# Trainium2 kernel on 8 cores: the next layer's first steps moved into the last feed-forward group of the layer before, weights loaded by casting transfers, and another order of small operations on ScalarE and VectorE

### What does this kernel compute?

```python
h = rmsnorm(x, norm_mix_pre[l])
p = h @ w_in[l]                                  # 1024 -> 2080
fp, qp, kp, vp, gp, af, ab = jnp.split(p, IN_OFFSETS, axis=-1)   # 512, 256, 256, 512, 512, 16, 16
y_f = fourier_mix(fp)                            # real part of a 2-D DFT over 4096 positions and 128 channels
y_g = gla_bidirectional(...)                     # gated linear attention, chunks, both directions
m = jnp.concatenate([y_f, y_g], axis=-1) @ w_out[l]
x = x + rmsnorm(m, norm_mix_post[l])
h2 = rmsnorm(x, norm_ffn_pre[l])
f = (silu(h2 @ w_ffn_gate[l]) * (h2 @ w_ffn_up[l])) @ w_ffn_down[l]    # 1024 -> 2816 -> 1024
x = x + rmsnorm(f, norm_ffn_post[l])
```

### What was edited?

- Layer border: the barrier between the layers goes. During the last group of layer 0, GpSimd loads the input weights of layer 1 by five casting transfers into SBUF that has come free; VectorE scales them in place between its products (`scale_w`), and TensorE turns and folds the Fourier columns between gate/up products 7 to 15. The first four row blocks of layer 1 are normalised from the residual rows still in SBUF and are transposed during the last down phase; three value projections are put ahead. The same loading is used for layer 0.
- Down phases: on ScalarE both square sums (`sq_x`) stand ahead of the decays; on VectorE scaling (`norm_x`), scans and decay products (`qe`) are in another order.
- Projection tiles: norms are interleaved with the evacuations, key transposes (`keT_a`) stand one product later, and GpSimd computes the previous states (`prevs_a`) behind the stores of queries and keys.
- The small DFT unit "n" of the even half is split in two.

```diff
...
-SEQ = [(r, c, 1) for r in "oe" for c in range(4)] + [("n", 0, 1), ("m", 0, 1)] + [("f", j, hf) for hf in range(2) for j in range(4)] \
-    + [(r, c, 0) for r in "oe" for c in range(4)] + [("n", 0, 0)]
-SEQ_BANK = [2, 3, 0, 1] * 4 + [2, 3, 0, 1, 0, 1, 6, 7, 6, 7, 6]
+SEQ = [(r, c, 1) for r in "oe" for c in range(4)] + [("n", 2, 1), ("m", 0, 1)] + [("f", j, hf) for hf in range(2) for j in range(4)] \
+    + [("o", c, 0) for c in range(4)] + [("n", 0, 0)] + [("e", c, 0) for c in range(4)] + [("n", 1, 0)]
+SEQ_BANK = [2, 3, 0, 1] * 4 + [2, 3, 0, 1, 0, 1, 6, 7, 6, 7, 6, 7]
...
-    a_xt = sp.ring(4, 1024)
-    a_hb = sp.ring(4, 1024, BF16)
-    a_stage = sp.ring(4, 544)
+    winv = sp.bf16(8 * INP).rearrange("p (c n) -> p c n", c=8)
...
-    mz = sp.bf16(4 * 512).rearrange("p (g c) -> p g c", g=4)
-    wfT = sp.bf16(8 * 512).rearrange("p (c n) -> p c n", c=8)
+    mzs = [Space(o, o + 1024).bf16(4 * 512).rearrange("p (g c) -> p g c", g=4) for o in (UT + 4096, WO)]
+    wfTs = [Space(o, o + 2048).bf16(8 * 512).rearrange("p (c n) -> p c n", c=8) for o in (UT + 5120, WO + 2056)]
...
+    def rows(l, t, j):
+        if l == 0 or t > 0:
+            return a_xt[j]
+        return xs[(28 + POS[j]) % 7]
+
+    def normed(l, t, j):
+        if l == 0 or t > 0:
+            return a_hb[j]
+        return e_hT[:, j * 1024:(j + 1) * 1024]
+
+    def down_bank(g, j):
+        return (0, 6, 4, 6)[j] if g == 7 else (0, 6, 6, 4)[j]
...
+        def turn(l, c):
+            w.wait_ge(s_wsc, l, 0, c)
+            if c >= 2:
+                w.wait_ge(*wfT_out(l, c - 2))
+            elif l == 0:
+                w.wait_ge(s_hT, l, 0, 2 + c)
+            tp = bank[c % 2 + (4 if l else 0)].bitcast(BF16)
+            for g in range(4):
+                i = e.transpose(out=tp[:, blk(g)], in_=winv[:, c, blk(g)], identity=identb)
+            i.then_inc(*s_wfT(l, c))
+
+        def fold_w(l, c):
+            w.wait_ge(*wfT_out(l, c))
+            if c >= 2:
+                w.wait_ge(*wz_out(l, c - 2))
+            for g in range(4):
+                i = e.matmul(bank[6 + c % 2], lhsT=wfTs[l > 0][:, c, blk(g)], rhs=mzs[l > 0][:, g, :], start=g == 0, stop=g == 3)
+            i.then_inc(*s_wz(l, c))
...
+                ahead = 3 if l > 0 and t == 0 else 0
+                if ahead:
+                    block(2)
+                    w.wait_ge(s_hT, l, 0, 0)
+                    project_v(0)
+                    project_v(1)
+                    w.wait_ge(s_hT, l, 0, 2)
+                    project_v(2)
+                    w.wait_ge(s_silu, l - 1, 8 * NF - 1)
+                w.wait_ge(s_hT, l, t, 3)
                 block(1)
-                for off in (512, 640, 768, 896):
-                    wide(off, 128)
-                    u += 1
+                for n in range(4):
+                    wide(512 + 128 * n, 128, t * NU + n)
...
-                    if h == 1 and t > 0:
+                    if h == (1 if t == 7 else 2) and t > 0:
                         keT_a(l, t - 1)
...
+                last = g == 7 and l + 1 < DEPTH
+                if last:
+                    transposes(l + 1, 0, 1)
                 down(g, 2)
                 if nxt:
                     turn_h(g + 1, 2)
                     turn_h(g + 1, 3)
+                if last:
+                    transposes(l + 1, 0, 0)
                 down(g, 3)
+                if last:
+                    transposes(l + 1, 0, 2)
+                    transposes(l + 1, 0, 3)
 
             def first_rows():
                 seq_unit(l, 18)
...
+                    if g == 7 and l + 1 < DEPTH:
+                        if 8 <= f < 16:
+                            if f == 8:
+                                w.wait_ge(s_rt1, l, "f", 27)
+                            fold_w(l + 1, f - 8)
+                        if 7 <= f < 15:
+                            if f == 7:
+                                w.wait_ge(s_mz, l + 1)
+                                w.wait_ge(s_rt1, l, "f", 27)
+                            turn(l + 1, f - 7)
...
                     if aft:
                         softplus(l, job_d(g + 2, 0, 0), bank[0])
                     sq_x(g + 1, 0)
-                    if aft:
-                        softplus(l, job_d(g + 2, 0, 1), bank[1])
-                        decays(l, job_d(g + 2, 0, 0))
                     sq_x(g + 1, 1)
                     if aft:
+                        decays(l, job_d(g + 2, 0, 0))
+                        softplus(l, job_d(g + 2, 0, 1), bank[1])
                         decays(l, job_d(g + 2, 0, 1))
+                if g == 7 and l + 1 < DEPTH:
+                    norm_a(l + 1, 0, 1)
                 sq_down(g, 1)
                 if nxt:
                     sq_mix(g + 1, 2)
@@ -1121,12 +1195,21 @@
...
+                if g == 7 and l + 1 < DEPTH:
+                    norm_a(l + 1, 0, 0)
+                    hT_a(l + 1, 0, (1,))
+                    sq_down(g, 2)
+                    norm_a(l + 1, 0, 2)
+                    hT_a(l + 1, 0, (0,))
+                    sq_down(g, 3)
+                    norm_a(l + 1, 0, 3)
+                    hT_a(l + 1, 0, (2, 3))
+                    return
                 sq_down(g, 2)
...
+        def scale_w(l, bi, c):
+            w.wait_ge(s_win[bi], *((l,) if bi < 4 else (l, 1)))
+            e.tensor_scalar(out=wblk(bi, c), in0=wblk(bi, c), scalar1=nwv[:, l, 0, c:c + 1], scalar2=None, op0=ALU.mult).then_inc(*s_wsc(l, bi, c))
+
+        def turned(l, c):
+            w.wait_ge(s_wfT, l, c)
+            e.tensor_copy(out=wfTs[l > 0][:, c, :], in_=bank[c % 2 + (4 if l else 0)].bitcast(BF16)[:, 0:512]).then_inc(*s_wfT_dve(l, c))
+
+        def folded(l, c):
+            w.wait_ge(s_wz, l, c)
+            e.tensor_copy(out=winv[:, c, 0:512], in_=bank[6 + c % 2]).then_inc(*s_wz_dve(l, c))
...
                     add_mix(g + 1, 1)
+                    norm_x(g + 1, 0)
                     if aft:
                         scan(l, job_d(g + 2, 0, 0))
-                    norm_x(g + 1, 0)
-                    if aft:
-                        scan(l, job_d(g + 2, 0, 1))
-                        qe(l, job_d(g + 2, 0, 0))
                     norm_x(g + 1, 1)
                     if aft:
+                        qe(l, job_d(g + 2, 0, 0))
+                        scan(l, job_d(g + 2, 0, 1))
                         qe(l, job_d(g + 2, 0, 1))
                     put_h(g + 1, 0)
                     put_h(g + 1, 1)
+                if g == 7 and l + 1 < DEPTH:
+                    norm_a(l + 1, 0, 1)
                 add_down(g, 1)
                 if nxt:
...
+                    if g == 7 and l + 1 < DEPTH:
+                        if f in (7, 9, 11, 13):
+                            turned(l + 1, f - 7)
+                        if f in (8, 10, 12, 14):
+                            folded(l + 1, f - 8)
+                        for i in range(2 * f - 4, 2 * f - 2) if f >= 2 else ():
+                            scale_w(l + 1, (0, 1, 4, 2, 3)[i // 8], i % 8)
...
+        def load_layer(l, order):
             e.memset(winv[:, :, 2064:2080], 0.0)
             e.memset(winv[:, :, 2096:2112], 0.0).then_inc(*s_wpad(l))
+            for bi in order:
+                lo, hi = WBLK[bi]
+                if bi < 4:
+                    e.dma_start(out=winv[:, :, lo:hi], in_=w_in[l, :, lo:hi].rearrange("(c p) n -> p c n", p=128)).then_inc(*s_win[bi](l))
+                else:
+                    for k in range(2):
+                        e.dma_start(out=winv[:, :, 2048 + 32 * k:2064 + 32 * k], in_=w_in[l, :, 2048 + 16 * k:2064 + 16 * k].rearrange("(c p) n -> p c n", p=128)).then_inc(*s_win[bi](l, k))
             e.dma_start(out=wal[0:16, :], in_=w_af[l]).then_inc(*s_wal(l, 0))
             e.dma_start(out=wal[32:48, :], in_=w_ab[l]).then_inc(*s_wal(l, 1))
...
-                if t > 1:
-                    prevs_a(l, t - 2)
-                if t > 0 and t < 7:
-                    ke(l, job_a(t - 1, 0))
                 if t < 7:
...
+                if t > 1:
+                    prevs_a(l, t - 2)
+                if t < 7:
                     w.wait_ge(*proj_out(l, u + 4))
                     e.dma_start(out=both(aT_d, t), in_=ast[t % 2].rearrange("p (j q) -> p j q", j=2)).then_inc(*s_oa(l, t))
                     if t > 0:
+                        ke(l, job_a(t - 1, 0))
                         ke(l, job_a(t - 1, 1))
                     w.wait_ge(*proj_out(l, u + 7))
                     w.wait_ge(*proj_out(l, u + 8))
...
+                elif l + 1 < DEPTH:
+                    w.wait_ge(s_psD, l, 7, 3)
+                    w.wait_ge(s_pl, l, job_d(7, 1, 1))
+                    load_layer(l + 1, (0, 1, 4, 2, 3))
                 down_phase(g)
...
+        def load_xa(l, t):
+            for j in range(4):
+                if l > 0 and t == 1:
+                    w.wait_ge(s_down, l - 1, 7, 3)
+                    w.wait_ge(s_xo[(24 + j) % 7], l - 1, 24 + j)
+                elif t > 0:
```

(142 more changed lines are left out.)

237 lines of the change are left out of this document (111 added, 126 removed).

### What did one profiled run look like?

How to read it: one execution, slowest core, us unless ns; L and a number is a source line. 1 busy time by engine, 2 the same in 40 slices (tenths; PEclk the granted TensorE clock), 3 DMA queues, 4 the chain that set the end, 5 groups by cost and what they waited for, 6 DMA issues and landing times.

```text
span 3236.9 us, 46068 instructions; the slowest of 8 cores (3204.4 to 3236.9 us)
## 1 busy us (share of the span) xinstructions
PE 2879.0 (89%) x15822; PEld 1354.1 (42%) x15822; DVE 1376.5 (43%) x1838; ACT 1180.8 (36%) x2361; POOL 548.5 (17%) x706
## 2 busy tenths in 40 slices
PE   2888778999999999999838888789999999999997
PEld 1444333444444444444314443344444444444443
DVE  1334562526345353533223445625354453525331
ACT  3555541414334241422135654414233241424221
POOL 0244421101011110100002443111011110101000
PEclk8999889999999999999969998899999999999998
DMA  6689648243343424332156894573333424333331
GB/s 162 129 198 152 140 131 221 95 163 125 114 141 105 159 86 154 124 121 104 53 165 164 195 156 134 138 198 131 121 134 105 156 90 154 118 140 118 121 111 40
DMA packets 211189, 434.29 MB, mean 134 GB/s; under 512 B 22257, under 2 KB 139442, under 8 KB 187410
## 3 DMA queue, kind: packets, MB, share of 16 engines
q1 hardware_dynamic: 128658, 298.77, 28.1%
q0 software_dynamic: 82304, 132.57, 18.4%
HBM read 401.56 MB, written 91.62 MB: 152 GB/s over the span
## 4 chain that ended last, share of the span: by engine, by line
PE 70%; ACT 8%; DVE 7%; issue 6%; DMA 6%; POOL 1%; SPq 1%; POOLq 0%; ACTq 0%; DVEq 0%
PE psum L892 19%; PE psum L897 18%; PE psum L809 12%; PE psum L774 7%; PE psum L649 5%; ACT arena L907 3%; PE psum L691 2%; DVE arena L1190 2%; DMA qT_d<-arena 2%; DVE arena L1178 1%; DMA arena<-gu_d 1%; DMA arena<-w_in 1%; ACT arena L919 1%; PE psum L556 1%; PE psum L609 1%
## 5 line engine op out<-in xcount | busy, mean ns | idle before, releaser
L892 PE MATMUL psum<-arena 128*128 128x512 bf16 x2816 | 676.3, 384 | 26.3 <-DMA arena<-gu_d 17.3
L897 PE MATMUL psum<-arena 128*128 128x512 bf16 x2816 | 670.5, 381 | 0.0
L1535 DVE TENSOR_TENSOR arena<-psum,arena 128x512 bf16<-128x512 f32 x352 | 243.3, 691 | 932.4 <-PE psum L897 932.4
L809 PE MATMUL psum<-arena 128*128 128x512 bf16 x2816 | 625.8, 381 | 7.1 <-DVE arena L1178 7.1
L1160 ACT ACTIVATE arena<-psum 128x512 bf16<-128x512 f32 x352 | 210.2, 597 | 1074.0 <-PE psum L892 1052.0
L897 PEld LDWEIGHTS psum<-arena 128*128 128x128 bf16 x2816 | 276.4, 98 | 338.3 <-issue 9.4
L809 PEld LDWEIGHTS psum<-arena 128*128 128x128 bf16 x2816 | 273.1, 98 | 339.0 <-issue 17.7
L892 PEld LDWEIGHTS psum<-arena 128*128 128x128 bf16 x2816 | 262.8, 98 | 342.0 <-issue 37.2
L649 PE MATMUL psum<-arena 128*128 128x512 bf16 (+1 forms) x1152 | 285.4, 405 | 68.7 <-DVE arena L1300 65.8
L1178 DVE SCALAR_TENSOR_TENSOR arena<-psum,arena 128x1024 f32<-128x1024 f32 x128 | 164.1, 1282 | 202.0 <-ACT arena L911 197.3
L907 ACT ACTIVATE arena<-psum 128x1024 bf16<-128x1024 f32 x128 | 130.2, 1017 | 294.9 <-PE psum L809 203.7
(11 more groups left out here) (134 smaller groups left out, 2557.2 us busy)
## 6 DMA issues: line engine op xcount, KB each, us to landing
arena<-gu_d SPq DMA_DIRECT2D x176, 1024.0 KB, 5.2
arena<-x SPq DMA_DIRECT2D x32, 512.0 KB, 11.1
arena<-w_in SPq DMA_DIRECT2D x64, 256.0 KB, 4.2
arena<-c_dft SPq DMA_DIRECT2D x16, 1024.0 KB, 17.1
arena<-x POOLq DMA_DIRECT2D x32, 512.0 KB, 8.1
xb_d<-arena POOLq DMA_DIRECT2D x32, 512.0 KB, 3.0
arena<-xb_d SPq DMA_DIRECT2D x32, 512.0 KB, 8.6
arena<-xb_d POOLq DMA_DIRECT2D x32, 512.0 KB, 7.4
```

Source lines behind the costliest of these rows:

```text
L809: i = e.matmul(bank[b0 + hf], lhsT=uTv[:, f, blk(j)], rhs=wdv[:, f, hf * 512:(hf + 1) * 512], start=f == 0, stop=f == NF - 1)
L892: i = e.matmul(pg, lhsT=wv[:, 0, c, fs], rhs=e_hTv[:, c, :], start=c == 0, stop=c == 7)
L897: i = e.matmul(pu, lhsT=wv[:, 1, c, fs], rhs=e_hTv[:, c, :], start=c == 0, stop=c == 7)
L1535: e.tensor_tensor(out=uTv[:, f, :], in0=bank[1 + (f % 2) * 2], in1=r_sg[f % 2], op=ALU.mult).then_inc(*s_u(l, n))
```

### What were the times without the change?

| | before |
|---|---|
| lowest of two runs | 3239.5 us |
| profiled execution, its own time | 3238.54 us |
| its span | 3236.9 us (cores 3204.4 to 3236.9) |
| TensorE matmul busy | 2879.0 us, 89% |
| VectorE busy | 1376.5 us, 43% |
| ScalarE busy | 1180.8 us, 36% |
| GpSimd busy | 548.5 us, 17% |
| chain that ended last, by engine | PE 70%, ACT 8%, DVE 7%, issue 6%, DMA 6% |
| mean granted TensorE clock of the slowest core | 0.961 |

### What did the forecast say?

TensorE was taken as the bound, 89% busy with 70% of the chain that ended last. Terms of 48 + 10 + 22 + 30 = 110 us off 3238.5 us gave 3130 us, 3080 to 3180 in 8 of 10 cases.

### What happened to the run time?

New time over old: 0.9581, so faster.

| | before | after |
|---|---|---|
| profiled execution, span | 3236.9 us | 3110.9 us |
| ratio of the times, 95% interval | 1 | 0.9581 (0.9545 to 0.9617) |
| chain that ended last, TensorE's share | 70% | 80% |

The forecast counts from the profiled 3238.5 us of before. 0.9581 of 3238.5 us is 3103 us, 136 us less.

A forecast was written before the change was run, and what follows sets the result against it.

The forecast's parts named there:

- The step for the down phases: Down phases: scaling ahead of a scan and a decay product saves 26 us in all, less 4 us for later decays.
- Border: Between the layers: weights prepared inside the last gate/up group, first rows normalised from SBUF; gain 48 us.
- The bound by the tail: Layer border: the tail behind the last down product (square sum, scaling, transposes) must remain, about 9 us.
- The charge of 14 us for new waits in the last group: Last gate/up group: VectorE copies folded blocks in line with products, its first scaling may wait for a load; 14 us.
- Projection tiles: Projection tiles: half of TensorE's wait for GpSimd's key product and VectorE goes, 16 us a layer, 30 us in both.
- Start: First 80 us: whole-block casting loads in place of a four-deep ring bring full speed about 10 us earlier.
- The strongest way to the other side: Weight load stalls the last group, moved scans cost 4 us in each of 14 phases: 3245 us; slower had 0.02.

### Why was the prediction right in direction, and which of its steps were wrong?

The forecast was 3130 us of 3238.5, a ratio of 0.9665, with 3080 to 3180 as range. Measured was 0.9581 (0.9545 to 0.9617), which is 3103 us: in the range, but 136 us of gain where 108 were forecast. The direction and the places were right. The step for the down phases failed, in its size and in its account of the cause; the sizes of the other terms came out near for reasons that are in part others.

**The main cause of the gain is the layer border, the second the down phases.** From the last gate product of layer 0 to the second projection tile of layer 1 the kernel before took 168.8 us and the changed one 90.7. The last gate/up group of layer 0 pays 19 us for it (layer 0's groups are 22.6 us longer than layer 1's, 3.8 before), so 59 us are left. With the orders of the down phases and of the projection tiles both put back the kernel still took 0.9813 of before: 61 us of gain for the border and the loading, 75 for the two sets of orders.

1. *Border, forecast 48 us; measured 59.* The bound by the tail was right: 9 us of idle time were forecast, 7.34 measured. The charge of 14 us for new waits in the last group was nearly right too, on the slowest core: 6.9 us for a product behind VectorE's scaling, which waited for the weight load for 13.35 us, and 5.7 us for folded blocks in four waits. Two of the eight cores have no wait of the first kind. With the weight work put back to the border the stretch was 38.2 us longer and the groups of layer 0 21.8 us shorter, so overlapping the weights is worth only 16 us net. The larger share comes with the rest of the border. TensorE's wait for the first transposes of layer 1 fell from 25.4 to 7.3 us (medians of the cores) and was still 7.1 us with the weight work put back: 18 us for the rows kept in SBUF and the missing barrier together. Some 14 us more, with the whole-block loads and the value projections put ahead, weren't separated. The term was too small by 11 us. 4.6 of them are the new order of the projection tiles, which also shortens the way from tile 0 to tile 1 and was counted elsewhere. 3.7 are a wait of the last down products for VectorE, forecast nowhere, which is gone in the kernel that gives them another PSUM bank; the end of layer 1, with the same banks, got 5.2 us shorter. That the bank did it wasn't tried alone. About 3 us are left.

2. *Down phases, forecast 22 us for both layers; measured 41. This is the step that failed.* The prediction took two thirds of the wait of TensorE's transposes for VectorE's scaling, 19 us a layer, and took off 4 us for later decays. The whole wait went: 20.3 us less from the first to the last gate product of layer 1, and nothing came back later. With both orders put back 24.7 us returned in layer 1 and 23.7 in layer 0 (cores 4 to 7 of both kernels), and 35 us in all by the ratio, with some 19 us either way. The prediction also gave the credit to VectorE's order. With only ScalarE's order put back, so that VectorE's new one stands alone, the wait in layer 1 was 24.4 us, more than the 18.8 before, and the groups took 10 us longer than before; with only VectorE's put back the wait was 17.1. Scaling needs the square sum, which stood behind decays on ScalarE; the decays need the scan, which now stands behind the first scaling on VectorE; each order alone leaves, or makes, a loop of waits between the two engines.

3. *Projection tiles, forecast 30 us; the orders are worth 32, but only 20 show.* Put back, on top of the down phases, they cost 32 us (11.4 and 12.0 between tile 1 and tile 7 of the layers, 3.5 and 4.6 up to tile 1). From before to after, the stretches from tile 1 to tile 7 show only 4.4 and 15.3 us. The waits that the forecast halved fell by more, from 32.8 to 12.5 us in layer 1 of the slowest core, but one of 6.5 us came with the new orders, of the decay logits for VectorE's state update, which the forecast hadn't. (Half of the wait, 16 us a layer, is 32 us, not 30.) In layer 0 the same tile orders as before took 223.4 us in the changed kernel, 216.4 in the kernel before: the rest of the change makes these tiles slower. With the weight loads held back behind the constants they took 203.6 us, where all kernels with the new orders and the early loads took 207.0 to 212.0, so 3 to 8 us of it go with the loading at the start; the rest is open.

4. *Start, forecast 10 us; measured 10.2, for a reason the prediction didn't see.* It was a hit by luck: two effects of opposite sign met. With the casting loads behind the constants the new start saves 27 us (tile 1 at 94.1 us instead of 121.4; 3.5 of them are the tile orders of step 3), and 17 of them are lost because the loads were issued beside the constants: ScalarE's first instruction waited until 46.6 us for small constants, 17.6 before.

The strongest way to the other side, stalls of the last group by the weight load and 4 us in each down phase by the moved scans, happened in its first half only: one stall of 6.9 us. Its 3245 us would have needed 59 us of such stalls beside the 56 of the scans. The moved scans cost nothing that shows.

The Trainium skill says in "DMA: Bandwidth & Descriptors", section "SWDGE vs HWDGE vs iDMA", that transfers issued from GpSimd and from SyncE use the same 16 engines and that each engine goes round between their queues. The runs agree with the sharing: the same constants let ScalarE start at 46.6 us beside the weight loads and at 17.6 ahead of them.

### What carries over to other kernels?

Where two in-order engines feed each other, an order is a property of the pair: change one alone and measure it, and the change may look harmful (10 us a layer slower here) though both together remove the wait. Look at a term's forecast that comes true, too, for two errors that cancel; here small constants ahead of the large loads, which another queue issues, brought tile 1 forward by 17 us. At a border between stages, separate what is hidden (weights, 38 us) from what the hiding costs in the stage before (22 us).

### What did the runs show of the hardware?

- Large casting loads delay small transfers on another queue. GpSimd issued the four casting loads of 1 MB between 1.65 and 7.1 us, and they landed 18.4 to 42.8 us after their issue; the norm weights, 4 KB and less, which SyncE needed 0.4 to 1.3 us each to issue in the kernel before, now took up to 8.76 us each.
- A short wait can cost more than itself. With ScalarE's order alone put back the transposes waited for up to 2.8 us, and the 1232 down products of layer 1 took 277.9 us. They took 272.9 us in the kernel before and with VectorE's order alone put back, where the longest such waits were 1.8 and 1.6 us. In the kernel with ScalarE's order put back the granted clock from 1327 to 1339 us, right behind a wait of 2.82 us, was 0.86, so part of the stretch ran at the lower level of 1.2 GHz, and the 44 products there took 11.35 us; from 1344 to 1354 us of the kernel before, behind a wait of 1.53 us, it was 1.00, and 44 products took 9.66 us. So, read on cores 7 and 2, 24.4 - 18.8 = 5.6 us more of waiting and 5.0 us of slower products account for about the 10.5 us (by the medians; 8 on these two cores) by which this kernel's groups of layer 1 are longer than those of before.
